# Matmul order in two 64-row stages of a hybrid decoder kernel: two row halves alternated, or one after the other

## The chip, the cores and the metric

The kernel runs on one core of a Trainium2 chip. The metric is the device time of one execution in microseconds (us), less is better. Before the change three runs took 681.44, 683.45 and 685.54 us, so the median is 683.45 us. The profile is of the run that took 685.54 us; its span from first to last instruction is 683.2 us.

## What is computed

One layer of a decoder for 512 prompt tokens and 8 x 4 sample tokens, width 1024, all in float32: modulated norm, one input projection, a gated short convolution beside a diagonal state-space model (S5), an output projection, then a mixture of 32 experts. The change lies in the S5 part, which the reference writes as a scan over positions:

```python
bu_re = jnp.einsum('bsgh,gph->bsgp', ug, bbar_re)
bu_im = jnp.einsum('bsgh,gph->bsgp', ug, bbar_im)
...
_, _, xr, xi = lax.associative_scan(_complex_affine_combine, (a_re, a_im, bu_re, bu_im), axis=1)
y = (jnp.einsum('bsgp,ghp->bsgh', xr, c_re.astype(f32))
     - jnp.einsum('bsgp,ghp->bsgh', xi, c_im.astype(f32)))
```

There are 32 groups of 16 channels (`GR`, `GH`), each with 64 complex states (`ST`). Two groups share the 128 partitions: the even group's 64 states lie on partitions 0 to 63, the odd group's on 64 to 127, and `e` is 0 or 1 for the two halves. `r` is 0 for the real part and 1 for the imaginary part; their products add up in PSUM.

## The kernel before

The kernel is written engine by engine, with semaphores by hand. Positions are taken in chunks of 8 (`CH`), so that the scan runs over 64 chunks. What happens inside a chunk is a product with a block Toeplitz matrix `T`; what comes from earlier chunks is a product of the chunk's starting state `X` with `CA`.

TensorE's work goes through a list of jobs (`bank_jobs`, lines 78 to 118). Job n uses PSUM bank n % 8; `open_job` (line 1388) waits until the bank's user eight jobs earlier has been copied out; `fill` (line 1385) raises `bank_full` with the job's last matmul, and ScalarE ("a") or VectorE ("v") then copies the bank. The order of the matmuls is the order of the code.

Around the change TensorE does, in this order: `project(0, "zu")` (L1428), transposes WT (L1463) and U1 (L1472), then **stage G** (L1482): the 16 x 128 blocks of `T`, for each of the 32 groups two matmuls (r = 0, 1) that contract over the 64 states of one half. Four groups of one half make a job ("G", (e, q)). The loop opens the banks of both halves and alternates between them, so consecutive matmuls use partitions 0 to 63 and 64 to 127 in turn. ScalarE copies the eight G banks (L722), and when the last is copied out, GpSimd's eight DMAs (L545) build `T`.

Then come the transposes U2 (L1492), the products S (L1503), the three projections "zc", "zv", "zb" (L1428 again, 192 matmuls), the modulation products `ada(4)` to `ada(9)` (L1412), and **stage Y**. In stage Y each group has one matmul over 128 rows with `T` (L1519) and two over the 64 rows of its half with `X` and `CA` (L1525). For each q the eight T matmuls of both banks come first, then sixteen X matmuls that alternate between the halves. ScalarE copies the eight Y banks (L748), TensorE waits for the last of them (L1530) and goes on with transposes YT (L1535), the sums of squares (L1545), the GLU product (L1557) and the output projection (L1566). The experts follow (L1658 to L1704).

The weight loads on the SyncE queue are tied to these jobs: three block buffers of 2 MB are reused in the order of `STREAM`, and the load of block n waits until the last job that reads block n - 3 is full (line 427). So `ada(6)` is loaded once "zb" is finished, `ada(7)` once `ada(4)` is finished, and so on. The loads after that (lines 455 to 477) wait for YT, for `ada(10)`, and for the experts' own progress.

One float32 `matmul` call shows as two MATMUL and two LDWEIGHTS records in the trace; a transpose shows as one of each.

Of the kernel before, what the change touches and what calls it, by code (L numbers as in the profile page):

```python
# [32 lines left out]
P = 128  # L33
# [13 lines left out]
YC = NB + NC  # L47
UC = YC + NB
GR, GH, ST = 32, 16, 64
# [81 lines left out]
def build(nc, t):  # L131
    ctx = ExitStack()
    with ctx:
# [7 lines left out]
        def at(k, *shape, rows=P, dt=F32):  # L141

            n = 1
            for s in shape:
                n *= s
            words = n if dt != BF16 else (n + 1) // 2
            v = arena[0:rows, KB(k):KB(k) + words]
            if dt != F32:
                v = v.bitcast(dt)
            if len(shape) == 1:  # L150
                return v
            names = "abcd"[:len(shape)]
            return v.rearrange(f"p ({' '.join(names)}) -> p {' '.join(names)}",
                               **{names[i]: shape[i] for i in range(1, len(shape))})
# [26 lines left out]
        X = [at(64, NJ, NB + 1 + NC), at(68.6875, NJ, NB + 1 + NC)]  # L181
# [5 lines left out]
        T = at(80, GR, CH * GH)  # L187
# [16 lines left out]
        u_pk = at(177, GR, UC)  # L204
# [155 lines left out]
        def job(name, key=0):  # L360
            return JOB_OF[(name, key)]

        def bank(n):
            return banks[n % 8]
# [5 lines left out]
        def wait_emptied(eng, n):  # L370

            owner, count = emptied(n)
            eng.wait_ge(bank_free[owner], count)
# [1008 lines left out]
        def _(pe):  # L1382
            mm = nc.tensor.matmul

            def fill(n, ins):
                ins.then_inc(bank_full, 1)

            def open_job(name, key=0):

                n = job(name, key)  # L1390
                assert n == open_job.next
                open_job.next += 1
                if n >= 8:
                    wait_emptied(pe, n - 8)
                return n, bank(n)
# [39 lines left out]
            for i in range(4):  # L1435
                pe.wait_ge(xn_ready, i + 1)
                for h in range(2):
                    n, bk = open_job("xT", (i, h))
                    for k in range(4):
                        ins = nc.tensor.transpose(bk[:, P * k:P * (k + 1)], x_tok[:, i, P * (4 * h + k):P * (4 * h + k + 1)], ident)  # L1440
                    fill(n, ins)
            pe.wait_ge(xn_ready, 5)
            n, bk = open_job("xTs")
            for k in range(KT):
                ins = nc.tensor.transpose(bk[:, NS_TOK * k:NS_TOK * (k + 1)], x_tok[0:NS_TOK, 4, P * k:P * (k + 1)],
                                          ident[0:NS_TOK, 0:NS_TOK])
# [4 lines left out]
            n, bk = open_job("modT")  # L1451
            for m in range(2 * KT):
                ins = nc.tensor.transpose(bk[:, ROWS * m:ROWS * (m + 1)], mod_row[:, P * m:P * (m + 1)], ident[0:ROWS, 0:ROWS])
# [5 lines left out]
            for r in range(2):  # L1459
                for q in range(4):  # L1460
                    n, bk = open_job("WT", (r, q))
                    for j in range(4):
                        ins = nc.tensor.transpose(bk[:, P * j:P * (j + 1)],  # L1463
                                                  w_p[r][:, 4 * q + j].rearrange("p l h -> p (l h)"), ident)
# [3 lines left out]
            for f in range(FT):  # L1468
                for h in range(2):
                    n, bk = open_job("U1", (f, h))  # L1470
                    for l in range(4):
                        ins = nc.tensor.transpose(bk[0:UC, P * l:P * (l + 1)], u_ph[:, f, 4 * h + l, :], ident)  # L1472
# [1 line left out]

            pe.wait_ge(ca_ready, 1)
            for q in range(4):
                opened = [open_job("G", (e, q)) for e in range(2)]
                for j in range(4):
                    for r in range(2):
                        for e, (n, bk) in enumerate(opened):  # L1480
                            half_p = slice(ST * e, ST * (e + 1))
                            ins = mm(bk[0:GH, P * j:P * (j + 1)], bb[r][half_p, 4 * q + j, :],  # L1482
                                     CA[r][half_p, 4 * q + j, 0:CH, :].rearrange("p d h -> p (d h)"),
                                     start=(r == 0), stop=(r == 1))
                            if j == 3 and r == 1:
                                fill(n, ins)

            wait_emptied(pe, job("U1", (3, 1)))
            for q in range(8):
                n, bk = open_job("U2", q)  # L1490
                for g in range(4):
                    ins = nc.tensor.transpose(bk[:, UC * g:UC * (g + 1)], u_cm[:, 4 * q + g].rearrange("p l h -> p (l h)"),  # L1492
                                              ident[0:UC, 0:UC])
# [4 lines left out]
            for q in range(4):  # L1498
                for r in range(2):
                    n, bk = open_job("S", (r, q))  # L1500
                    for j in range(4):
                        for e in range(2):
                            ins = mm(bk[ST * e:ST * (e + 1), UC * j:UC * (j + 1)], WT[r][:, 4 * q + j, ST * e:ST * (e + 1)],  # L1503
                                     u_pk[:, 2 * (4 * q + j) + e, :], start=True, stop=True)
# [7 lines left out]
            pe.wait_ge(scan_done, 1)  # L1512
            pe.wait_ge(T_built, 16 * CH)
            for q in range(4):
                opened = [open_job("Y", (q, e)) for e in range(2)]
                for e, (n, bk) in enumerate(opened):
                    for j in range(4):
                        jj = 4 * q + j
                        mm(bk[0:YC, P * j:P * (j + 1)], u_pk[:, 2 * jj + e, 0:YC], T[:, 2 * jj + e, :], start=(j == 0), stop=False)  # L1519
                for j in range(4):  # L1520
                    jj = 4 * q + j
                    for r in range(2):
                        for e, (n, bk) in enumerate(opened):
                            half_p = slice(ST * e, ST * (e + 1))
                            ins = mm(bk[0:YC, P * j:P * (j + 1)], X[r][half_p, jj, 0:YC],  # L1525
                                     CA[r][half_p, jj, 1:CH + 1, :].rearrange("p d h -> p (d h)"),
                                     start=False, stop=(j == 3 and r == 1))
                            if j == 3 and r == 1:
                                fill(n, ins)
            wait_emptied(pe, job("Y", (3, 1)))  # L1530
            for f in range(FT):
                for h in range(2):
                    n, bk = open_job("YT", (f, h))
                    for l in range(4):
                        ins = nc.tensor.transpose(bk[:, YC * l:YC * (l + 1)], y_cm[:, 4 * h + l, 8 * f:8 * f + 8, :].rearrange("p g h -> p (g h)"),  # L1535
                                                  ident[0:YC, 0:YC])
# [15 lines left out]
            for m in range(FT):  # L1552
                for h in range(2):
                    n, bk = open_job("gl", (m, h))
                    for k in range(FT):
                        pe.wait_ge(gelu_done, k + 1)
                        ins = mm(bk[:, 0:HTOK], w[:, k, P * m:P * (m + 1)], yT[:, k, HTOK * h:HTOK * (h + 1)],  # L1557
                                 start=(k == 0), stop=(k == FT - 1))
# [29 lines left out]
            for i in range(6):  # L1588
# [4 lines left out]
                if i > 0:  # L1593
                    rows = TILES[i - 1][1]
                    pe.wait_ge(h2_ready, i)
                    for h in range(2):
                        n, bk = open_job("hT", (i - 1, h))
                        for k in range(4):
                            kk = 4 * h + k
                            ins = nc.tensor.transpose(bk[:, P * k:P * k + rows], h2[(i - 1) % 2][0:rows, P * kk:P * (kk + 1)],  # L1600
                                                      ident[0:rows, 0:rows])
# [7 lines left out]
                if i > 0:  # L1609
                    rows = TILES[i - 1][1]  # L1610
                    n, bk = open_job("rl", i - 1)
                    wait_emptied(pe, job("hT", (i - 1, 1)))
                    pe.wait_ge(wr_in, 32)
                    for k in range(KT):
                        ins = mm(bk[0:rows, 0:NG + NE], h2T[(i - 1) % 2][:, k, 0:rows], wr[:, k, :],
                                 start=(k == 0), stop=(k == KT - 1))
# [5 lines left out]
            n, bk = open_job("pos")  # L1622
            for i in range(6):
                out = bk[:, NE * i:NE * (i + 1)]
                for j in range(min(i, 4) + 1):
                    own = j == i
                    ins = mm(out, tri if own else ones_b, mask_b[:, j, :], start=(j == 0), stop=(j == min(i, 4)))
# [176 lines left out]
```

## Time and profile before

| | value |
|---|---|
| median of 3 runs | 683.45 us |
| the profiled run, its time | 685.54 us |
| its span | 683.2 us |
| TensorE matmul busy | 514.9 us (75%) |
| VectorE busy | 284.9 us (42%) |
| ScalarE busy | 117.6 us (17%) |
| GpSimd busy | 97.6 us (14%) |
| stage G on TensorE | 84.33 to 91.42 us |
| stage Y on TensorE | 214.04 to 229.29 us |

PE is TensorE's matmuls and PEld its weight loads, which may lie beside them; DVE is VectorE, ACT ScalarE, POOL GpSimd, SP SyncE. Busy time adds up only the time in which an engine has at least one instruction under way. A record's duration is its latency, and matmul records overlap, so the pace of a group is its stretch over its count, not its mean duration.

### The profile page before, as it was taken

To read this page: it belongs to the slowest core of one execution; us is meant where nothing else is said; L and a number is where in the kernel's file an instruction comes from. 1 tells how busy PE (TensorE), PEld (TensorE's weight loads), DVE (VectorE), ACT (ScalarE), POOL (GpSimd) and SP (SyncE) were. 2 spreads that over 40 slices of the span, in tenths; PEclk is the share of its full clock that TensorE was granted. 3 is DMA by queue.
4 is the path that set the end of the run, shared out by engine and by line. 5 is a ranking of instruction groups with operands and counts; after the bars stand their busy time and mean duration, and the time that the engine had idled before them with its cause. 6 is when DMAs were issued, how large, how long until landed. Compare 5 with 4: busy or idle time off the path is not lost.

```text
span 683.2 us, 8768 instructions
## 1 busy us (share of the span) xinstructions
PE 514.9 (75%) x3444; PEld 310.8 (45%) x3444; DVE 284.9 (42%) x629; ACT 117.6 (17%) x205; POOL 97.6 (14%) x123
## 2 busy tenths in 40 slices
PE   0669999999947999998732997887878788867200
PEld 0558888888836885454431432332223232222000
DVE  6579748977223412444573131222121212110196
ACT  4511531000010421221211010001010100000151
POOL 4020020001000321100112011111010101100156
PEclk9879999999999889999965998999898989999755
DMA  8892342304099780010199869999999999994333
GB/s 290 375 269 111 125 45 27 124 4 127 0 381 417 245 312 0 1 61 32 39 406 369 343 267 418 414 415 409 410 399 413 383 411 386 418 403 163 147 156 131
DMA packets 31517, 168.21 MB, mean 246 GB/s; under 512 B 6475, under 2 KB 6683, under 8 KB 20123
## 3 DMA queue, kind: packets, MB, share of 16 engines
q1 hardware_dynamic: 24004, 149.94, 55.8%
q0 software_dynamic: 7472, 17.71, 8.5%
q8 instruction: 27, 0.44, 0.4%
q14 instruction: 14, 0.11, 0.0%
HBM read 161.13 MB, written 13.18 MB: 255 GB/s over the span
## 4 chain that ended last, share of the span: by engine, by line
PE 56%; DMA 24%; DVE 8%; SPq 4%; POOL 3%; issue 3%; ACT 2%; DVEq 0%; POOLq 0%; ACTq 0%
PE bank L1428 17%; DMA arena<-in_w_exp 17%; PE bank L1675 12%; PE bank L1566 7%; DMA arena<-in_w_ada 5%; PE bank L1704 5%; PE bank L1557 3%; PE bank L1412 2%; SPq L444 2%; DVE arena L894 2%; PE bank L1545 1%; PE bank L1658 1%; DMA arena<-h_rows,arena 1%; POOL arena L643 1%; DVE arena L903 1%
## 5 line engine op out<-in xcount | busy, mean ns | idle before, releaser
L1675 PE MATMUL bank<-arena 128*64 128x512 f32 x512 | 135.2, 688 | 49.7 <-DMA arena<-in_w_exp 47.7
L1428 PE MATMUL bank<-arena 128*128 128x272 f32 x512 | 119.6, 397 | 3.7 <-ACT arena L687 3.7
L1428 PEld LDWEIGHTS bank<-arena 128*128 128x128 f32 x512 | 98.3, 192 | 24.3 <-issue 3.8
L1675 PEld LDWEIGHTS bank<-arena 128*64 128x64 f32 x512 | 44.4, 157 | 139.0 <-issue 116.4
L894 DVE TENSOR_TENSOR arena<-arena 128x16 f32<-128x16 f32 (+11 forms) x196 | 94.5, 482 | 22.8 <-ACT arena L757 15.6
L1308 DVE COPY arena<-bank 128x256 f32<-128x256 f32 x16 | 6.8, 424 | 159.9 <-PE bank L1688 159.9
L1412 PE MATMUL bank<-arena 128*9 128x128 f32 x768 | 32.7, 346 | 35.5 <-DMA arena<-in_w_ada 31.5
L1704 PE MATMUL bank<-arena 128*64 128x512 f32 x256 | 58.2, 596 | 1.6 <-DVE arena L1308 1.6
L1566 PE MATMUL bank<-arena 128*128 128x512 f32 x128 | 58.0, 609 | 0.0
L623 POOL DMA_INDIRECT expert_rows<-arena x16 | 16.1, 1005 | 221.5 <-DVE arena L1316 188.9
L1412 PEld LDWEIGHTS bank<-arena 128*9 128x9 f32 x768 | 26.0, 114 | 41.1 <-issue 23.4
L1566 PEld LDWEIGHTS bank<-arena 128*128 128x128 f32 x128 | 24.4, 195 | 28.5 <-issue 28.1
L903 DVE SCALAR_TENSOR_TENSOR arena<-arena 128x16 f32<-128x16 f32 (+7 forms) x52 | 29.9, 575 | 17.4 <-POOL arena L522 11.1
L830 ACT ACTIVATE arena<-bank 128x256 f32<-128x256 f32 x16 | 6.2, 384 | 173.5 <-PE bank L1675 173.5
L814 ACT ACTIVATE arena<-bank 128x512 f32<-128x512 f32 x32 | 19.1, 597 | 78.8 <-PE bank L1704 53.1
L1704 PEld LDWEIGHTS bank<-arena 128*64 128x64 f32 x256 | 17.2, 137 | 29.8 <-issue 29.0
L1316 DVE COPY arena<-bank 128x512 f32<-128x512 f32 x16 | 11.1, 692 | 40.7 <-PE bank L1704 40.7
L967 DVE TENSOR_TENSOR arena<-bank,arena 9x128 f32<-9x128 f32 x48 | 13.6, 284 | 30.8 <-PE bank L1412 29.4
L1658 PE MATMUL bank<-arena 128*128 128x128 f32 x128 | 17.5, 282 | 7.7 <-DMA arena<-h_rows,arena 7.7
L613 POOL DMA_INDIRECT arena<-h_rows,arena x16 | 16.8, 1049 | 37.2 <-DVE arena L1284 24.0
L1658 PEld LDWEIGHTS bank<-arena 128*128 128x128 f32 x128 | 15.1, 146 | 8.6 <-issue 8.6
L1557 PE MATMUL bank<-arena 128*128 128x272 f32 x64 | 17.7, 444 | 0.0
(178 smaller groups left out, 468.7 us busy)
## 6 DMA issues: line engine op xcount, KB each, us to landing
arena<-in_w_exp SPq DMA_DIRECT2D x64, 1024.0 KB, 15.2
arena<-in_w_exp SPq DMA_DIRECT2D x64, 512.0 KB, 11.4
arena<-in_w_ada SPq DMA_DIRECT2D x12, 2048.0 KB, 12.3
arena<-in_w_in SPq DMA_DIRECT2D x4, 2048.0 KB, 13.1
arena<-in_w_out SPq DMA_DIRECT2D x2, 2048.0 KB, 9.8
arena<-expert_rows SPq DMA_DIRECT2D x4, 1024.0 KB, 7.9
arena<-in_x_prompt SPq DMA_DIRECT2D x4, 512.0 KB, 6.8
arena<-in_x_prompt POOLq DMA_DIRECT2D x4, 512.0 KB, 10.3
```

The lines of the kernel that those rows point to most:

```text
L613: pool.indirect_dma_start(out=xg[c % 2], out_offset=None, in_=h2_d[:, :], in_offset=bass.IndirectOffsetOnAxis(ap=idx[:, c, 1:2], axis=0), ...
L623: pool.indirect_dma_start(out=y_d[:, :], in_=yo[c % 2], in_offset=None, out_offset=bass.IndirectOffsetOnAxis(ap=idx[:, c, 0:1], axis=0), b ...
L814: return nc.scalar.activation(out, src, ACT.Copy)
L894: link(V.tensor_tensor(out, a, b, op))
L903: link(V.scalar_tensor_tensor(out=out, in0=a, scalar=s, in1=b, op0=op0, op1=op1))
L1412: ins = mm(bk[32 * j:32 * j + ROWS, 0:QC], silT[:, k, :], w[:, k, QC * j:QC * (j + 1)], start=(k == 0), stop=(k == KT - 1))
L1428: ins = mm(bk[:, 0:HTOK], w[:, k, P * f:P * (f + 1)], hT[:, k, HTOK * h:HTOK * (h + 1)], start=(k == 0), stop=(k == KT - 1))
L1557: ins = mm(bk[:, 0:HTOK], w[:, k, P * m:P * (m + 1)], yT[:, k, HTOK * h:HTOK * (h + 1)], start=(k == 0), stop=(k == FT - 1))
L1566: ins = mm(bk[0:rows, :], src[:, k, t0:t0 + rows], wo[h][:, k0 + k, :], start=(k == 0), stop=(k == FT - 1))
L1658: ins = nc.tensor.transpose(banks[h // 4][:, P * (h % 4):P * (h % 4 + 1)], xg[c % 2][:, P * h:P * (h + 1)], ident)
L1675: ins = mm(out[CAP * e:CAP * (e + 1), :], x[:, 4 * h + kk, CAP * e:CAP * (e + 1)], slot[(2 * c + e) % NSLOT][h][:, kk, :], start=(h == 0 a ...
L1704: ins = mm(banks[6 + col][CAP * e:CAP * (e + 1), :], heT[c % 2][:, h, CAP * e:CAP * (e + 1)], slot[(2 * c + e) % NSLOT][2 + h][:, 512 * co ...
```

## The change

In stage G and in stage Y the loop over the halves `e` becomes the outer one. A bank is opened, all its matmuls are issued, it is handed over, and only then is the other half's bank opened. In stage Y the T matmul and the two X matmuls of one group now follow each other directly, where the T matmuls of a whole pair of banks used to come first. The matmuls themselves, their operands and banks are the same in number and shape; `start` is now set at each group's T matmul and `stop` at its second X matmul.

```diff
             for q in range(4):
-                opened = [open_job("G", (e, q)) for e in range(2)]
-                for j in range(4):
-                    for r in range(2):
-                        for e, (n, bk) in enumerate(opened):
-                            half_p = slice(ST * e, ST * (e + 1))
+                for e in range(2):
+                    n, bk = open_job("G", (e, q))
+                    half_p = slice(ST * e, ST * (e + 1))
+                    for j in range(4):
+                        for r in range(2):
                             ins = mm(bk[0:GH, P * j:P * (j + 1)], bb[r][half_p, 4 * q + j, :],
                                      CA[r][half_p, 4 * q + j, 0:CH, :].rearrange("p d h -> p (d h)"),
                                      start=(r == 0), stop=(r == 1))
-                            if j == 3 and r == 1:
-                                fill(n, ins)
+                    fill(n, ins)
...
             for q in range(4):
-                opened = [open_job("Y", (q, e)) for e in range(2)]
-                for e, (n, bk) in enumerate(opened):
+                for e in range(2):
+                    n, bk = open_job("Y", (q, e))
+                    half_p = slice(ST * e, ST * (e + 1))
                     for j in range(4):
                         jj = 4 * q + j
-                        mm(bk[0:YC, P * j:P * (j + 1)], u_pk[:, 2 * jj + e, 0:YC], T[:, 2 * jj + e, :], start=(j == 0), stop=False)
-                for j in range(4):
-                    jj = 4 * q + j
-                    for r in range(2):
-                        for e, (n, bk) in enumerate(opened):
-                            half_p = slice(ST * e, ST * (e + 1))
-                            ins = mm(bk[0:YC, P * j:P * (j + 1)], X[r][half_p, jj, 0:YC],
+                        out = bk[0:YC, P * j:P * (j + 1)]
+                        mm(out, u_pk[:, 2 * jj + e, 0:YC], T[:, 2 * jj + e, :], start=True, stop=False)
+                        for r in range(2):
+                            ins = mm(out, X[r][half_p, jj, 0:YC],
                                      CA[r][half_p, jj, 1:CH + 1, :].rearrange("p d h -> p (d h)"),
-                                     start=False, stop=(j == 3 and r == 1))
-                            if j == 3 and r == 1:
-                                fill(n, ins)
+                                     start=False, stop=(r == 1))
+                    fill(n, ins)
```

Stage G on TensorE, the first two of its eight banks. A row is a call, with the bank it writes; bank6 belongs to the lower half of the partitions, bank7 to the upper. Before:

```order
L1482 MATMUL bank6<-arena 16x128
L1482 MATMUL bank7<-arena 16x128
L1482 MATMUL bank6<-arena 16x128
L1482 MATMUL bank7<-arena 16x128
L1482 MATMUL bank6<-arena 16x128
L1482 MATMUL bank7<-arena 16x128
```

After:

```order
L1482 MATMUL bank6<-arena 16x128 x8
L1482 MATMUL bank7<-arena 16x128 x8
L1482 MATMUL bank0<-arena 16x128 x8
L1482 MATMUL bank1<-arena 16x128 x8
L1482 MATMUL bank2<-arena 16x128 x8
```

The halves took turns with every call; now eight calls of one half stand together.

Stage Y on TensorE, its first two banks: bank4 for the lower half, bank5 for the upper. L1519 is the T matmul and L1525 the X matmul. Before:

```order
L1519 MATMUL bank4<-arena 72x128 x4
L1519 MATMUL bank5<-arena 72x128 x4
L1525 MATMUL bank4<-arena 72x128
L1525 MATMUL bank5<-arena 72x128
L1525 MATMUL bank4<-arena 72x128
L1525 MATMUL bank5<-arena 72x128
```

After, where the T matmul is line 1520 and the X matmul line 1522:

```order
L1520 MATMUL bank4<-arena 72x128
L1522 MATMUL bank4<-arena 72x128 x2
L1520 MATMUL bank4<-arena 72x128
L1522 MATMUL bank4<-arena 72x128 x2
L1520 MATMUL bank4<-arena 72x128
L1522 MATMUL bank4<-arena 72x128 x2
L1520 MATMUL bank4<-arena 72x128
L1522 MATMUL bank4<-arena 72x128 x2
L1520 MATMUL bank5<-arena 72x128
```

A block of 8 T calls and a block of 16 X calls became 8 times 1 T call and 2 X calls, all X calls of a bank on the same half.

## Rows read from the trace of the kernel before

**Rows 1.** Chain that ended last, by time: start us, us, what; G to Y.

```profile
77.34 3.49 PE bank L1463 x32
80.84 3.49 PE bank L1472 x32
84.33 7.09 PE bank L1482 x128
91.42 2.10 PE bank L1492 x28
...
94.49 4.65 PE bank L1503 x128
99.14 88.21 PE bank L1428 x384
...
187.37 9.37 DMA arena<-in_w_ada
...
196.77 3.41 PE bank L1412 x64
...
201.82 10.25 DMA arena<-in_w_ada
...
212.11 1.94 PE bank L1412 x64
214.04 1.90 PE bank L1519 x16
215.94 1.90 PE bank L1525 x32
...
227.34 1.95 PE bank L1525 x32
229.29 1.07 ACT arena L748 x2
```

**Rows 2.** One line's instructions, L1482: duration ns min/median/max, first and last start.

```profile
L1482 PEld LDWEIGHTS bank<-arena x128: 89/93/93, 84.3 to 91.0; 64*16 64x16 f32 x128
L1482 PE MATMUL bank<-arena x128: 269/269/280, 84.3 to 91.2; 64*16 64x128 f32 x128
```

**Rows 3.** The same view for L1463, L1519 and L1525.

```profile
L1463 PEld LDWEIGHTS bank<-arena x32: 139/140/142, 77.0 to 80.5; 128*128 128x128 f32 x32
L1463 PE MATMUL bank<-arena x32: 272/273/273, 77.2 to 80.6; 128*128 128x128 f32 x32
...
L1525 PEld LDWEIGHTS bank<-arena x128: 136/140/140, 215.9 to 228.9; 64*72 64x72 f32 x128
L1525 PE MATMUL bank<-arena x128: 269/269/327, 215.9 to 229.0; 64*72 64x128 f32 x128
```

**Rows 4.** Timeline of PEld, Y: start us, us, engine line, count [idle before <-releaser].

```profile
215.87 1.74 PEld L1525 LDWEIGHTS bank<-arena 64*72 64x72 f32 x32 [0.17 <-issue]
...
217.77 1.73 PEld L1519 LDWEIGHTS bank<-arena 128*72 128x72 f32 x16 [0.17 <-issue]
```

**Rows 5.** Timeline of ACT, the copies of the Y banks.

```profile
223.01 2.05 ACT L748 ACTIVATE arena<-bank 72x512 f32<-72x512 f32 x4 [33.01 <-DMA mod_rows<-arena]
...
229.27 1.08 ACT L748 ACTIVATE arena<-bank 72x512 f32<-72x512 f32 x2 [2.72 <-PE bank L1525]
```

**Rows 6.** Timeline of DVE, where stage G's successors reach it.

```profile
78.18 2.56 DVE L903 SCALAR_TENSOR_TENSOR arena<-arena 128x2304 f32<-128x2304 f32 x1
92.17 2.22 DVE L1037 COPY arena<-bank 128x320 f32<-128x320 f32 x4 [11.43 <-PE bank L1492]
...
183.77 0.44 DVE L1109 TENSOR_TENSOR arena<-bank,arena 128x272 f32<-128x272 f32 x1 [3.22 <-PE bank L1428]
```

**Rows 7.** Stretches: us, busy of PE, PEld, DVE, ACT, POOL, granted clock, DMA share, GB/s.

```profile
84.33:91.42 7.09, 7.09 (x130) 6.29 (x130) 0.00 (x0) 4.54 (x9) 0.00 (x0) 1.00 0.02 7
187.40:214.00 26.60, 14.08 (x385) 11.16 (x377) 6.81 (x22) 2.02 (x1) 2.54 (x5) 0.87 0.97 385
196.80:200.20 3.40, 3.33 (x64) 2.26 (x64) 0.00 (x0) 0.00 (x0) 0.00 (x0) 0.57 1.07 455
214.04:215.94 1.90, 1.90 (x19) 1.74 (x20) 1.69 (x5) 0.00 (x0) 0.00 (x0) 1.00 0.97 414
```

## The prediction

> **What bounds the kernel now.** The first view to read is the chain of work that ended last, in order of time [rows 1]. From the projection before stage G to the transposes after stage Y, TensorE is on it with hardly a break; the other pieces are two loads of `w_ada` and ScalarE's last copy of the Y banks. Stage G is a piece of it, 7.09 us, and stage Y another, 214.04 to 229.29, 15.25 us. So what is added in either stage has nothing to hide behind on TensorE itself. The second thing to see is the pace. The 32 transposes of L1463, which use all 128 rows and stream 128 columns, take 3.49 us, 0.109 us a record. The 128 records of stage G stream 128 columns each as well, but use 64 rows, and take 7.09 us, 0.055 a record. In stage Y a block of 16 T records takes 1.90 us and a block of 32 X records takes 1.90 us [rows 1]. The third view, the instructions of one line, says why: a 64-row record lasts 269 ns, a 128-row record 273 ns [rows 2, 3]. One alone isn't faster. Twice as many of them end in the same time, so two are under way at once, one in each half of the rows. That is what the alternation of the halves gives, and what the change takes away.
>
> **Does a delay carry to the end?** I followed both stages forward. Before G: VectorE's `CA` was done at 80.74 (78.18 + 2.56), and after it VectorE sat idle 11.43 us until U2 [rows 6], so all of its scan work begins after G and moves with it. On the way from G to Y, VectorE waits for TensorE 3.2 us before its last products of "zb" [rows 6], so it isn't close to being late, and its share moves by the same amount. The `w_ada` load of 9.37 us begins at 187.37, in the instant in which "zb" ends [rows 1], because block 10 takes the buffer of block 7; the next waits for an `ada` job, so the loads move too and absorb nothing. After Y the late weight loads wait for YT, and the expert loads wait for `ada(10)` and the norms, which lie behind Y. No load on the path has a start of its own in time. I take the whole delay as carried.
>
> **Stage G.** All 64 calls, 128 records, remain. With eight calls on one half together, each record waits for its predecessor: 128 x 0.109 = 13.95 us, plus what the 7.09 us hold beyond 64 x 0.109 = 6.98, that is 0.11, so 14.06 in place of 7.09, +7.0. At the seven changes from one half to the other the first record of the new half may still start beside the last of the old, which gives back up to 7 x 0.109 = 0.8. Since that is what neighbours on different halves do now, I take most of it: **+6.4 us**. Bounds: 0, if a 64-row record took half the time by itself, and +7.0. ScalarE's copies of the G banks become evenly spread; the last pair's two copies become one behind the last matmul, but U2's own transposes (2.10 us [rows 1]) are what TensorE does there, so nothing is gained.
>
> **Stage Y, the matmuls.** 64 T records stay at 0.109, 6.98 us. The 128 X records, now one after another on one half, need 13.95 in place of 6.98. That is +7.0, with no boundary to give back, since a T call with all 128 rows stands between the halves.
>
> **Stage Y, the switches.** 16 T records at 0.109 are 1.744 us, and the block takes 1.90; 32 X records in pairs are 1.744 too, and their block takes 1.90 [rows 1]. Each block thus has 0.155 us beyond its records. PEld shows where: 0.17 us idle before the first weight load of each block, in both directions, T to X and X to T, put down to "issue", that is to no other engine [rows 4]. There are eight blocks now. The new order has 32 times T then X, 64 blocks, so 56 switches more: 56 x 0.155 = **+8.7 us**. Put together, one group costs 6 x 0.109 + 2 x 0.155 = 0.964 us, and 32 groups 30.8 us, against 15.25: +15.6. Bounds for the 56 switches: 0, if the gap shrinks away between short blocks, and 0.20 each (11.2 us), if nothing of the next weight load is prepared behind a block of one call. I take the measured 0.155, because it is the same after 16 and after 32 records and in both directions.
>
> The Trainium skill has a rule for it (TensorEngine Tiling (Array Packing), Key Properties): changing the tiling mode, and not just the tile, drains the engine. The gap at each change of L1519 and L1525 fits; by this rule the change within G from half to half costs nothing and each T/X change costs a drain.
>
> **Behind stage Y.** Both banks of a pair filled together, so two ScalarE copies, 1.07 us, stand between the last matmul and YT [rows 1]. Now the lower half's bank is full 3.9 us earlier and one copy is left, about 0.55: **-0.5 us**. ScalarE starts these copies at 223.01, when the stored modulation rows let it [rows 5]. With G's delay that is 229.4, and Y then runs from 220.4 to 251.3, so the wait stays covered and ScalarE has caught up long before the last bank. The stores and loads of the gate rows that GpSimd issues beside Y get more room. The changed `start` and `stop` flags cost nothing: number and shape of the records are the same.
>
> **Sum.** +6.4 + 15.6 - 0.5 = +21.5 us. Against the profiled run, 685.54, that is 707.0. That run was the slowest of three and lies 2.1 over their median; against the median of 683.45 it is **705 us**, +3.1%. Its own range is 702 to 708: G 5.9 to 7.0, the switches give or take a tenth, and the 2 us by which runs differ.
>
> **Rivals.**
>
> *The switches are cheap (10%).* The gap of 0.155 might be a cost of coming from a long, full queue, and vanish when blocks are of one or two calls. Against it: same size behind 16 and 32 records. Time: 705 - 8.7 = 696.3.
>
> *Part of the delay is absorbed (4%).* If something beside the path, not seen here, starts early and covers G's share, 6.4 us go: 698.6. Against it: the load at 187.37 begins exactly with the end of "zb".
>
> *A 64-row record alone is twice as fast (3%).* If 0.055 us belonged to the 64-row shape and not to the alternation, G would stay and Y would pay the switches alone: 8.7 - 0.5 = +8.2, 691.7. Against it: equal durations, 269 and 273 ns, with equal columns.
>
> *Not slower (1%).* If rows set the pace of a record, as in the last case, and the gap belongs not to the change between 64 and 128 rows but to the pair of banks that is worked on, then neither term remains, and one copy less behind Y gives 683.45 - 0.5 = 683. It decides once a lone 64-row record costs 0.055 or less and T to X within a bank no gap. Against it: T to X in one pair of banks has its gap already.
>
> *The clock falls in stage Y (5%).* In the stretch before Y, with TensorE busy 14.08 of 26.6 us, the mean granted clock is 0.87, and 64 records of L1412 take 3.41 us where it was 0.57 and 1.94 later at full clock [rows 1, 7]. During G and Y it was 1.00. New Y works on half its rows and pauses in 64 gaps. Were it at 1.2 GHz throughout, its 192 records would cost 3.41/1.94 = 1.76 times as much, + 192 x 0.083 = 15.9 us: 721. For less than the whole stage it is a part of that. Against it: a stage busy half the time kept 2.4 GHz for most of it, and Y would be busy two thirds by records.
>
> *Weight loads come out from under the matmuls (3%).* With the halves alternating, each half's load lies beside the other half's matmul. If a load couldn't lie beside a matmul on its own rows, each record would pay its load too: 128 x 0.093 in G and 128 x 0.140 in Y [rows 2, 3], + 11.9 + 17.9 = 29.8 us: 735. Against it: L1463 loads all 128 rows for every record, 140 ns, and still goes at 0.109. The Trainium skill states it as a rule (TensorE: Matmul & The Clock Gate, The mechanism: loads overlap matmuls in flight only where the row group differs); L1463 at 0.109 speaks against it here.
>
> **How the numbers follow.** The forecast has 74%. With the rivals of 696 and 699 inside and the far ones outside, about 12% plus the forecast's own tails are left out of a range of 696 to 709. A measurement here tells about 0.5%, 3.4 us, from no change. Slower by more than that holds for all cases but "not slower": 0.97 after allowing for a partly wrong mix of the small ones; within 0.5% gets 0.02, faster 0.01.
>
> **What would show it.** In the new profile's chain: G about 13.4 us for 128 records (6 to 7: the rows set the pace; over 20: the weight loads). Y about 31 us for 192 records: 22 would mean cheap switches. PEld in Y idle some 0.17 us before each of 64 blocks, 10 us in all; granted clock 1.00 in Y; one ScalarE copy of 0.55 behind Y. From the end of Y on, all stretches as before, 21 to 22 us later. If the stages grow as said and the end doesn't move by as much, my reading of the loads was wrong.

## The result, and the profile after

The changed kernel takes 705.9 us (median of 4 runs, 701.56 to 709.45), the kernel before 683.19 us (4 runs, 681.44 to 685.54). Of all 21 runs of the changed kernel on record 17 are fast (700.25 to 709.45, median 703.39) and 4 slow (729.84 to 733.30, mean granted clock 0.843 to 0.846 against 0.878 to 0.886), and every ratio here goes by fast runs alone. The ratio is 1.0297, 95% interval 1.0256 to 1.0338: slower by 20.3 us, between 17.5 and 23.1. That fits the median of the 17 runs, 20.2 us over 683.19; the median of the first four lies 22.7 over it. Here and below a difference with a range is worked out from the ratio, and need not equal the difference of the two medians. The forecast was 705, in a range of 696 to 709.

The same chain as in [rows 1], of the changed kernel, start us, us, what. Each call's line moved up by a few: T is L1520 now, X is L1522, U2 L1491, YT L1531, the sums of squares L1541, GLU L1553, the output projection L1562.

```profile
82.92 11.13 PE bank L1482 x128
...
101.76 88.21 PE bank L1428 x384
...
189.99 8.80 DMA arena<-in_w_ada
...
214.07 3.60 PE bank L1412 x64
217.68 0.63 PE bank L1520 x2
...
218.99 0.37 PE bank L1520 x2
219.35 0.58 PE bank L1522 x4
...
248.58 0.60 ACT arena L748
...
249.22 4.10 PE bank L1531 x32
253.32 7.22 PE bank L1541 x40
```

Three things are to be seen. Stage G takes 11.13 us for the same 128 records that took 7.09. Stage Y runs from 217.68 to 248.55, 30.87 us in place of 15.25, and a group with one T call (0.37) and two X calls (0.58) costs 0.95 us, every time but the first (0.63 and 0.68, still at the low clock). Third, what lies between and behind the stages is unchanged in kind: the projections take 88.21 us to the hundredth, a load still begins with the end of "zb", and one ScalarE copy stands behind Y. But the last modulation product (3.60 us, 1.94 before), YT (4.10, 2.24 before) and the sums of squares (7.22, 5.98 before) are slower too. The stretches say why; columns as in [rows 7]:

```profile
214.07:217.68 3.61, 3.61 (x65) 2.47 (x66) 0.72 (x2) 0.00 (x0) 0.50 (x1) 0.50 0.96 345
217.68:248.55 30.87, 30.86 (x192) 20.09 (x192) 4.16 (x13) 4.04 (x7) 5.58 (x11) 0.99 0.47 172
249.22:253.32 4.10, 4.10 (x34) 4.10 (x34) 3.02 (x6) 1.91 (x2) 0.00 (x0) 0.50 0.00 0
253.32:260.55 7.23, 7.23 (x42) 7.20 (x41) 3.52 (x7) 3.25 (x4) 2.90 (x6) 0.50 0.85 309
```

The sums of squares in the kernel before:

```profile
232.64:238.62 5.98, 5.98 (x41) 5.95 (x40) 4.91 (x10) 2.27 (x4) 0.04 (x1) 0.60 0.85 301
```

The granted clock is 0.50, that is 1.2 GHz, on both sides of Y, and 0.99 in Y itself. Ahead of Y and in YT this is new, 1.00 before; in the sums of squares it was low before too, 0.60. In the second row TensorE's matmuls cover the 30.87 us, but its weight loads only 20.09. The timeline of the weight loads shows the holes:

```profile
228.45 0.20 PEld L1520 LDWEIGHTS bank<-arena 128*72 128x72 f32 x2 [0.17 <-issue]
228.82 0.42 PEld L1522 LDWEIGHTS bank<-arena 64*72 64x72 f32 x4 [0.17 <-issue]
```

It is the gap of [rows 4]; with 32 blocks of T and 32 of X it now stands 64 times, 10.9 us in all.

Where the time went, from the start of G to the start of the output projection (84.33 to 256.22 before, 82.92 to 278.25 after, +23.4 us):

| | before | after | difference |
|---|---|---|---|
| stage G | 7.09 | 11.13 | +4.0 |
| end of G to start of Y | 122.62 | 123.63 | +1.0 |
| stage Y | 15.25 | 30.87 | +15.6 |
| end of Y to YT | 1.11 | 0.67 | -0.4 |
| YT and sums of squares | 8.22 | 11.33 | +3.1 |
| GLU | 17.60 | 17.70 | +0.1 |

From there to the end the two profiles differ by 0.2 us, and before G the changed one is 1.4 ahead, which makes the 21.8 us between the spans, 683.2 and 705.0.

### The profile page after: what moved, and what is told of

It is laid out like the page before. It is cut to its first block, busy times and chain, and to the rows that moved or that the text cites. A ratio compares the mean times of both kernels' runs of the same rounds, so it can differ in the third digit from the quotient of the medians.

```text
span 705.0 us, 8761 instructions
## 1 busy us (share of the span) xinstructions
PE 539.7 (77%) x3444; PEld 325.0 (46%) x3444; DVE 283.6 (40%) x629; ACT 118.9 (17%) x205; POOL 97.9 (14%) x123
## 4 chain that ended last, share of the span: by engine, by line
PE 57%; DMA 23%; DVE 8%; SPq 3%; POOL 3%; issue 3%; ACT 1%; DVEq 0%; POOLq 0%; ACTq 0%
PE bank L1428 17%; DMA arena<-in_w_exp 16%; PE bank L1671 11%; PE bank L1562 7%; PE bank L1700 5%; DMA arena<-in_w_ada 4%; PE bank L1522 3%; PE bank L1553 3%; PE bank L1412 2%; SPq L444 2%; DVE arena L894 2%; PE bank L1520 2%; PE bank L1482 2%; PE bank L1541 2%; PE bank L1654 1%
## 5 line engine op out<-in xcount | busy, mean ns | idle before, releaser
L1671 PE MATMUL bank<-arena 128*64 128x512 f32 x512 | 135.5, 689 | 49.1 <-DMA arena<-in_w_exp 47.1
L1428 PE MATMUL bank<-arena 128*128 128x272 f32 x512 | 119.2, 396 | 3.7 <-ACT arena L687 3.7
L1671 PEld LDWEIGHTS bank<-arena 128*64 128x64 f32 x512 | 44.7, 157 | 138.4 <-issue 115.5
L1562 PE MATMUL bank<-arena 128*128 128x512 f32 x128 | 58.0, 609 | 0.0
L1562 PEld LDWEIGHTS bank<-arena 128*128 128x128 f32 x128 | 24.4, 195 | 28.5 <-issue 28.0
L903 DVE SCALAR_TENSOR_TENSOR arena<-arena 128x16 f32<-128x16 f32 (+7 forms) x52 | 29.9, 575 | 17.5 <-POOL arena L522 11.1
L1316 DVE COPY arena<-bank 128x512 f32<-128x512 f32 x16 | 11.1, 692 | 40.7 <-PE bank L1700 40.7
L967 DVE TENSOR_TENSOR arena<-bank,arena 9x128 f32<-9x128 f32 x48 | 13.6, 284 | 31.6 <-PE bank L1412 30.2
L1654 PE MATMUL bank<-arena 128*128 128x128 f32 x128 | 17.5, 282 | 7.8 <-DMA arena<-h_rows,arena 7.8
L1522 PE MATMUL bank<-arena 64*72 64x128 f32 x128 | 21.0, 284 | 0.0
## 6 DMA issues: line engine op xcount, KB each, us to landing
arena<-in_w_exp SPq DMA_DIRECT2D x64, 1024.0 KB, 15.3
arena<-in_x_prompt POOLq DMA_DIRECT2D x4, 512.0 KB, 11.1
```

Of the source, the lines that this page charges most:

```text
L903: link(V.scalar_tensor_tensor(out=out, in0=a, scalar=s, in1=b, op0=op0, op1=op1))
L1428: ins = mm(bk[:, 0:HTOK], w[:, k, P * f:P * (f + 1)], hT[:, k, HTOK * h:HTOK * (h + 1)], start=(k == 0), stop=(k == KT - 1))
L1522: ins = mm(out, X[r][half_p, jj, 0:YC], CA[r][half_p, jj, 1:CH + 1, :].rearrange("p d h -> p (d h)"), start=False, stop=(r == 1))
L1562: ins = mm(bk[0:rows, :], src[:, k, t0:t0 + rows], wo[h][:, k0 + k, :], start=(k == 0), stop=(k == FT - 1))
L1654: ins = nc.tensor.transpose(banks[h // 4][:, P * (h % 4):P * (h % 4 + 1)], xg[c % 2][:, P * h:P * (h + 1)], ident)
L1671: ins = mm(out[CAP * e:CAP * (e + 1), :], x[:, 4 * h + kk, CAP * e:CAP * (e + 1)], slot[(2 * c + e) % NSLOT][h][:, kk, :], start=(h == 0 a ...
```

## The experiments

Each kernel is the kernel before with the edit shown, but for `e6_full_rows` and `e10_changed_again`, which start from the changed kernel, and `e8_t_all_lazy` and `e9_t_all_dve`, whose edits stand against the experiment before them. `...` marks lines left out. The medians of the kernel before on the same chips are given with each. In the edits of stage Y `t_mm` and `x_mm` are helpers that issue one T or one X matmul with the operands of before.

**One stage at a time.** `e1_g_only` has the changed loop in stage G alone:

```diff
-                opened = [open_job("G", (e, q)) for e in range(2)]
-                for j in range(4):
-                    for r in range(2):
-                        for e, (n, bk) in enumerate(opened):
+                for e in range(2):
+                    n, bk = open_job("G", (e, q))
+                    for j in range(4):
+                        for r in range(2):
...
+                    fill(n, ins)
```

> Stage G in the new order (one half of the rows after the other), stage Y as before. Theory: the two edits add up and each delay reaches the end, G costs what its own stretch shows in the changed kernel, 11.13 us for 128 records in place of 7.09. So stage G 11.1 us, the time +4.0 us on the kernel before, 687.2, with the clock behind Y as before (YT 2.2 us). Rival, the delay of G is absorbed by a load or by VectorE before Y: time within 1 us of before. Rival, my forecast for G of 13.4 us: +6.4.

It took 688.39 us (10 runs) against 682.44, ratio 1.0075 (1.0048 to 1.0101), which is +5.1 us, between 3.3 and 6.9. G takes 11.13 us in its profile, as in the changed kernel. So G's share is carried to the end; the rival of an absorbed delay is out, and my +6.4 for the stage is out by the stretch. The last modulation product is slow in this profile too, 3.37 us at a clock of 0.55.

`e2_y_only` has the changed loop in stage Y alone:

```diff
-                opened = [open_job("Y", (q, e)) for e in range(2)]
...
+                for e in range(2):
+                    n, bk = open_job("Y", (q, e))
...
```

> Stage Y in the new order, stage G as before. Theory: Y 30.6 us where the clock is full (32 groups of 6 x 0.109 + 2 x 0.155) in place of 15.25, one copy of 0.6 us behind it in place of 1.07, so +15.1 us. If the lower clock that the changed kernel showed behind Y (YT 4.10 in place of 2.24 us, the sums of squares 7.2 in place of 6.0) belongs to the new order and not to chance, +3 on top: 683.2 + 18 = 701. If it is chance, the profile here shows YT at 2.2 us and the time is 698.

It took 698.31 us (4 runs) against 682.44, ratio 1.0241 (1.0195 to 1.0288), +16.4 us, between 13.3 and 19.7. Chain of this kernel, start us, us, what:

```profile
213.62 0.37 PE bank L1521 x2
213.99 0.58 PE bank L1523 x4
...
244.17 0.60 ACT arena L748
...
244.82 2.25 PE bank L1532 x32
```

T is L1521 and X L1523 here. Stage Y is 30.5 us (213.62 to 244.15) and YT is back at 2.25. The two edits together, 5.1 + 16.4 = 21.5, make up the whole change within the intervals.

**Concurrency and switches apart.** `e3_y_t_first` keeps the halves one after the other and gives each bank its T matmuls first:

```diff
-                opened = [open_job("Y", (q, e)) for e in range(2)]
...
+                for e in range(2):
+                    n, bk = open_job("Y", (q, e))
+                    for j in range(4):
+                        t_mm(bk, e, 4 * q + j, j == 0)
+                    for j in range(4):
+                        for r in range(2):
+                            ins = x_mm(bk, e, 4 * q + j, r, j == 3 and r == 1)
+                    fill(n, ins)
```

> Stage Y with the halves one after the other, but in each bank the four T matmuls first and then its eight X matmuls; stage G as before. This keeps the loss of concurrency and takes away most of the added changes between 128 and 64 rows: 16 blocks instead of 64. Theory (0.109 a record, 0.155 a change): 192 x 0.109 + 16 x 0.155 = 23.4 us, +8.2 on Y, -0.5 behind it, so +7.7, 690.9. Rival, the changes cost nothing and the 30.6 us come from something else in the order, such as X following T on the same columns: Y stays near 30 us.

`e4_y_alt_per_group` keeps the alternation and mixes T between the X matmuls:

```diff
                 opened = [open_job("Y", (q, e)) for e in range(2)]
-                for e, (n, bk) in enumerate(opened):
...
                 for j in range(4):
...
+                    for e, (n, bk) in enumerate(opened):
+                        t_mm(bk, e, 4 * q + j, True)
                     for r in range(2):
                         for e, (n, bk) in enumerate(opened):
...
+                            ins = x_mm(bk, e, 4 * q + j, r, r == 1)
```

> Stage Y with the halves alternating as before, but the T matmuls no longer ahead of the whole bank: per j two T matmuls (one for each half), then four X matmuls in alternation; stage G as before. This keeps the concurrency and adds changes between 128 and 64 rows: 32 blocks in place of 8. Theory: 128 spacings of 0.109 (64 T records, 64 pairs of X) + 32 x 0.155 = 18.9 us, +3.7 us, 686.9. Rival, switches cheap in short blocks: under 16 us, no difference.

The chain of `e3_y_t_first`, T is L1516 and X L1520:

```profile
212.76 1.02 PE bank L1516 x8
213.78 1.89 PE bank L1520 x16
...
236.14 0.60 ACT arena L748
```

The chain of `e4_y_alt_per_group`, with the same two lines:

```profile
213.28 0.59 PE bank L1516 x4
213.87 0.59 PE bank L1520 x8
```

In `e3_y_t_first` (e3 for short, and so on below) 8 T records take 1.02 and 16 X records 1.89: 8 x 0.109 + 0.15 and 16 x 0.109 + 0.15. The stage lasts 23.4 us (212.76 to 236.12), and the kernel takes 690.9 us against 682.44, ratio 1.0125 (1.0076 to 1.0174), +8.5. In e4 4 T records take 0.59, and 8 X records, in pairs, take the same 0.59: 4 x 0.109 + 0.15 each. 32 such blocks are 18.9 us. The kernel took 687.21 against 682.44, ratio 1.0079 (1.0048 to 1.0110), +5.4 between 3.3 and 7.5, with 3.7 expected from the stage. A change between 128 and 64 rows therefore costs 0.15 us in blocks of 2, 4, 8, 16 and 32 records, with and without alternation. The rival of cheap switches is out.

**Is it the rows?** `e6_full_rows` has the changed order, with all matmuls of G and Y over all 128 rows, so that they hold other values than the reference's; the edit is the same in both stages:

```diff
-                    half_p = slice(ST * e, ST * (e + 1))
+                    half_p = slice(0, P)
```

> The order of the changed kernel in both stages, but every G and X matmul contracts over all 128 rows in place of the 64 of its half, so what G and Y hold is not the reference's. Same calls, columns and banks, no half and no change between 128 and 64 rows left. Theory: a record takes 0.109 us with 64 or 128 rows, the gaps of Y belong to the change of the row count: Y 192 x 0.109 = 20.9 to 21.1 us (30.6 in the changed kernel), and G 128 x 0.109 = 14.0 (11.1 in the changed kernel), since no two halves overlap at the seven changes. Time: before + 6.9 + 5.8 - 0.5 = +12.2, 694.7. Rival, the rows set the pace: over 0.109 a record, G about 2 x 11. Rival, the gap belongs to the change of line, bank or accumulation: Y stays at 30.

Its chain, start us, us, what:

```profile
83.19 14.08 PE bank L1482 x128
...
219.12 0.37 PE bank L1520 x2
219.49 0.44 PE bank L1522 x4
219.93 0.22 PE bank L1520 x2
220.15 0.44 PE bank L1522 x4
```

Two T records take 0.22 and four X records 0.44, 0.109 each, with no gap at all but the first one, which comes behind the modulation product. Y is 21.1 us (219.12 to 240.25). Same lines, same banks, same accumulation, same order as in the changed kernel: the 9.4 us up to 30.5 are the changes of the row count and nothing else. And a lone 64-row record isn't faster than a 128-row one, for the 64-row X records of e3 go at the same 0.109. Both halves of the "not slower" rival are gone. The whole kernel's time, 958 us, says nothing: the outputs are not the reference's, the number of passes over the experts is read from the data, and the expert stage ran twice (1024 records of L1671 in place of 512).

G is 14.08 us here, and 11.13 with halves. The difference, 2.95 us over seven changes of half, is 0.42 us each, nearly four records of 0.109.

**How far apart may the halves stand?** `e5_runs` has in G runs of 1, 2, 4 and 8 calls on one half, on lines 1485, 1492, 1500 and 1507, and in Y X matmuls in runs of 2 calls (L1542). The edit in Y is shown; in G the four pairs of banks are written out one after the other:

```diff
...
                 for j in range(4):
...
-                    for r in range(2):
-                        for e, (n, bk) in enumerate(opened):
+                    for e, (n, bk) in enumerate(opened):
+                        for r in range(2):
...
```

> How far apart may the two halves stand and still overlap? Stage G with the halves changing after 1 call in the first pair of banks, after 2 calls in the second, after 4 in the third and after 8 in the fourth (as in the changed kernel), each pair on a line of its own; in stage Y, T first as before, the X matmuls changing half after every 2 calls. In the changed kernel each change of half in G gave back 0.42 us, as if some 4 records of the new half could start beside the last ones of the old. Theory, TensorE looks about 4 records ahead past a half that is busy: pairs of banks take 1.75, 1.75, about 2.2 and 3.1 us, and the X blocks in Y stay at 1.90. Rival, as I had it in the prediction, only the neighbouring record overlaps (0.1 a change): 1.75, 2.7, 3.2, 3.4, and the X blocks 2.9.

The chain, and below it the timeline of PE at the change from L1500 to L1507:

```profile
83.57 1.85 PE bank L1485 x32
85.42 1.76 PE bank L1492 x32
87.18 1.89 PE bank L1500 x29
89.07 0.02 PE bank L1507
...
89.30 0.09 PE bank L1500
89.39 2.65 PE bank L1507 x29
...
217.71 1.96 PE bank L1542 x32
```

```profile
88.80 0.28 PE L1507 MATMUL bank<-arena 64*16 64x128 f32 x1
88.91 0.27 PE L1500 MATMUL bank<-arena 64*16 64x128 f32 x1
88.92 0.27 PE L1507 MATMUL bank<-arena 64*16 64x128 f32 x1
89.02 0.27 PE L1500 MATMUL bank<-arena 64*16 64x128 f32 x1
89.03 0.27 PE L1507 MATMUL bank<-arena 64*16 64x128 f32 x1
89.12 0.27 PE L1500 MATMUL bank<-arena 64*16 64x128 f32 x1
```

Runs of two calls, four records, cost nothing against strict alternation: 1.76 us for 32 records, against 1.85. The runs of four calls take 2.2 us (87.18 to 89.39), those of eight 3.0 (89.07 to 92.04), as the theory of four records had it (2.2 and 3.1). The whole is 8.48 us, against 8.8 by that theory, which had not counted that the third and the fourth pair of banks share 0.3 us as well, and 11.1 by my earlier one. In Y the X block takes 1.96 with runs of two calls, 1.90 with strict alternation. The timeline shows it record by record: three records of L1507 start ahead of the last three of L1500, though every call of L1507 stands behind every call of L1500 in the program. One run of this kernel was taken, 686.49 us against 682.5; its G alone would give +1.4, the last modulation product took 3.31 us at a clock of 0.55, where it takes 1.94 at full clock, and the rest is within what single runs differ by.

The Trainium skill (TensorE: Matmul & The Clock Gate, The mechanism) has matmuls start strictly in program order. These rows differ from that, by up to three records across a change of half, and what is measured here decides for this case.

**A quicker stage Y.** If each change costs 0.15 us, fewer should pay. `e7_t_all` opens all eight banks, does all T matmuls, then all X matmuls:

```diff
+            opened = [[open_job("Y", (q, e)) for e in range(2)] for q in range(4)]
+            for q in range(4):
+                for e, (n, bk) in enumerate(opened[q]):
+                    for j in range(4):
+                        t_mm(bk, e, 4 * q + j, j == 0)
...
```

> Could the stage be quicker than before? Stage G as before; in stage Y all eight banks are opened first, then all 32 T matmuls, then all 64 X matmuls with the halves alternating: 2 blocks in place of 8. Theory: 6 changes less, 6 x 0.155 = 0.93 us: Y 128 x 0.109 + 2 x 0.155 = 14.3 in place of 15.25, time -0.9 us or 0.14%, which is less than the runs can tell. Rival, the banks come free or are copied too late when all are held open, and Y or what follows waits: Y over 15.25 or more than the 1.07 us of copies behind it.

```profile
211.06 1.98 PE bank L1412 x64
...
213.07 0.29 DVE arena L967
...
214.02 0.30 DVE arena L967
...
214.46 7.18 PE bank L1516 x64
221.63 7.19 PE bank L1520 x128
```

It took 684.05 against 682.5 us, ratio 1.0019 (0.9993 to 1.0045): no gain. The chain shows what ate it: a new wait of 1.4 us for VectorE (L967), because the eighth bank still held the last modulation product. The rival, that holding all banks open costs a wait, was right, though the stage itself took its 14.4 us. `e8_t_all_lazy` opens each bank just ahead of its T matmuls; the edit is against e7:

```diff
-            opened = [[open_job("Y", (q, e)) for e in range(2)] for q in range(4)]
+            opened = {}
             for q in range(4):
-                for e, (n, bk) in enumerate(opened[q]):
+                for e in range(2):
+                    n, bk = opened[q, e] = open_job("Y", (q, e))
...
```

> Stage Y with all 32 T matmuls ahead of all 64 alternating X matmuls, as in e7_t_all, but each bank is opened only ahead of its own T matmuls. In e7 TensorE stood still for 1.4 us ahead of the first T matmul, from 213.04 to 214.46, since the eighth bank had first to be emptied of the last modulation product. Theory: that wait is gone, Y 7.1 + 7.2 = 14.3 us directly behind the modulation products (15.25 before), time -0.9 us, within what the runs can't tell. Rival: the wait comes back at a later bank, and Y stays at 15.2 or more.

T and X took 7.14 and 7.19 us, 14.3 together, right behind the modulation product. The time, 682.92 against 684.02, has the ratio 1.0001 (0.9977 to 1.0025): the 0.9 us can't be told from nothing, as expected. `e9_t_all_dve` adds to e8 the copy of the last bank by VectorE:

```diff
+    jobs += [("Y", (q, e), "v" if (q, e) == (3, 1) else "a") for q in range(4) for e in range(2)]
...
+            done(V.tensor_copy(y_cm[:, :, 25:32:2, :].rearrange("p l g h -> p g l h"),
+                               bank(n)[0:YC, :].rearrange("p (g l h) -> p g l h", g=4, l=CH)))
...
+            wait_emptied(pe, job("Y", (3, 0)))
```

> As e8_t_all_lazy, and the last Y bank is copied by VectorE, beside ScalarE's copy of the bank before it, so that one copy and not two stands behind Y. Theory: Y 14.3 us, the piece behind it about 0.6 in place of 1.07, together -1.4 us on before, 0.2%, at the edge of what the runs can tell. Rival: both engines write to the same tile and slow each other, or VectorE comes late, and the piece behind Y stays over 1 us.

Chain of `e9_t_all_dve`; T is L1525, X L1529, YT L1552:

```profile
212.71 7.14 PE bank L1525 x64
219.85 7.19 PE bank L1529 x128
227.04 0.58 ACT arena L750
...
227.95 2.21 PE bank L1552 x32
```

The pieces from the start of T to the start of YT are 15.24 us, against 16.36 before (214.04 to 230.40), so 1.1 of the 1.4 us expected are there: VectorE's copy takes 0.69 and starts at 227.16. The kernel took 680.53 us (10 runs) against 684.02, ratio 0.9945 (0.9918 to 0.9972). It is quicker than the kernel before by 3.8 us, between 1.9 and 5.3. That is more than the stage explains, and the rest isn't accounted for. Its profile needs 3.4 us less from the start of G to the output projection: 1.1 in the stage and the copy, 0.6 ahead of Y, and 1.6 in the sums of squares, 4.42 us at a clock of 0.83, where they took 5.98 at 0.60. But e8's profile has nearly the same, 4.53 us at 0.81, and e8 was no quicker than before.

**The clock.** `e10_changed_again` is the changed kernel as it is, for a second profile.

> The changed kernel once more, for a second profile. G 11.1 and Y 30.6 us are settled. In its first profile the clock was 0.50 in the last modulation product (3.60 us in place of 1.94), in YT (4.10 in place of 2.24) and in the sums of squares (7.2 in place of 6.0). If that belongs to the new order, the same three stretches are slow again. If it is chance, one or more of them are back at the short time, as YT was in the kernel with stage Y alone changed (2.25).

```profile
84.11 11.13 PE bank L1482 x128
...
215.28 1.94 PE bank L1412 x64
...
248.41 2.24 PE bank L1531 x32
250.65 7.06 PE bank L1541 x40
...
274.20 10.30 PE bank L1562 x24
```

The modulation product and YT are back at full clock, the sums of squares are long again, at 0.50. G is 11.13 and Y 30.5. From the start of G to the output projection this profile needs 190.1 us, 18.2 more than before, where the first had 23.4 more; the run took 701.53 us. The modulation product, the first calls of Y, YT, the sums of squares and GLU differ by 5.3 us between the two profiles, which is all of it. So the low clock in the modulation product and in YT isn't a fixed part of the new order, and it moved a single run of the same program by some 5 us.

The sums of squares are another matter: the clock is low in them in every profile, before the change too. They take 4.18 us at 0.88 in e6, 5.98 at 0.60 before, and 7.06 and 7.22 at 0.50 in the two profiles of the changed kernel. The last modulation product is at 0.50 to 0.55 in three of the five profiles in which G differs from before (the changed kernel's first, e1, e5), and at 1.00 in all seven in which it doesn't. Whether the order in G has a part in that is open.

## Why the prediction was right, and where it wasn't

**What bounds the kernel.** Right: both stages lie on the chain, and each alone moved the time by about what its stretch grew (e1, e2).

**Two records at once.** Right: 0.109 us for a lone 64-row record and for a 128-row one (e3, e6), half of that in alternation.

**Stage G.** The mechanism was right, the size was not. I had +6.4 us; measured +4.04. The term that failed is what the seven changes of half give back. I took at most one record each, 0.6 of a possible 0.8 us, because neighbours overlap in the alternating order; that order can't show whether records farther apart would overlap too. The runs showed nearly four records each, 0.42 us, 2.95 in all (e5, e6).

**Stage Y, matmuls and switches.** Right: 0.964 us a group and 30.8 in all were forecast, 0.955 and 30.5 to 30.9 measured. The changes of the row count cost 0.15 us each in every block length that was tried. G has no gap at its changes of half, Y has one at each change of the row count. The rule of the Trainium skill (TensorEngine Tiling (Array Packing), Key Properties) is that changing the mode, not the tile alone, drains the engine. These traces agree with it.

**Behind Y.** -0.5 forecast, -0.44 measured for the copy. But "all stretches as before" from the end of Y on was wrong: YT and the sums of squares took 3.1 us more in the profiled run, at the lower clock.

**The delay is carried.** Right: the load at the end of "zb" moved with it (187.37 to 189.99), and nothing in the profiles absorbed it.

**The sum.** 21.5 us was forecast. The terms as measured at full clock are 4.04 + 15.3 - 0.44 = 18.9 us, and the runs gave 20.3 (17.5 to 23.1), which leaves room for both. That my total lay so near is in part luck: G was 2.4 us too high, and the low clock, which the sum had left out, made up for it in the profiled run. The 17 runs fit that in kind: the 7 with a mean clock of 0.882 or less took 701.6 to 709.5 us, the 10 at 0.884 or more 700.3 to 704.4. Where the clock was low in them isn't shown.

**The rivals.** Cheap switches fell with e3 and e4, the absorbed delay with e1, the pace set by rows with e6. Weight loads did not come out from under the matmuls: X records of one half follow each other at 0.109 with loads of 140 ns. The clock didn't fall in Y itself (0.99), but beside it: in the modulation product and in YT in one profile of two, and in the sums of squares in both, lower than before.

## What to carry to other kernels

Where two matmuls use different halves of the rows, their order is worth up to a factor of two (7.09 us for G in alternation, 14.08 over full rows, where nothing overlaps), and it needn't be strict alternation: runs of two float32 calls per half overlap as well as single ones, runs of eight keep less than half of the gain (11.13 us). That is measured for matmuls of 128 columns. Matmuls over 128 rows and over 64 rows should stand in blocks, since each change costs 0.15 us here, however short the block; one group at a time, that was more than half of stage Y's loss. Before opening banks early for it, look at which job still holds the last of them.

## What wasn't expected of the hardware

TensorE looks past a busy half. Up to four records of the other half ran beside the last four of the current half: 11.13 us for G with seven changes of half, 14.08 with none, and in e5 three records of the later line started between those of the earlier one. Beyond that distance the overlap ends: runs of eight calls took 3.0 us where runs of two took 1.76. What sets the distance, a number of records or something else, isn't shown.
